# Spatial gating of a gMLP mixer done group by group between the chunks of the u projection

### What does this kernel compute?

```python
def chunk_gmlp(a_u, a_v, ln_g, ln_b, w_s, b_s):
    ...
    u = jax.nn.gelu(a_u)
    v = layernorm(jax.nn.gelu(a_v), ln_g, ln_b)
    vc = v.reshape(bt, t // ln, ln, A_GROUPS, A_GROUP_DIM)
    causal = jnp.tril(jnp.ones((ln, ln), dtype=bool))
    w = jnp.where(causal, w_s[:, :ln, :ln], 0.0).astype(v.dtype)
    bias = b_s[:, :ln].T[None, None, :, :, None].astype(v.dtype)
    s = jnp.einsum('gij,bcjgd->bcigd', w, vc) + bias
    return u * s.reshape(bt, t, A_WIDTH), v

def merge(a_out, o_c, o_s, o_w, g_br, g_a, g_b, w_pa, w_pb, w_o):
    ...
    y_a = jnp.einsum('btc,cd->btd', a_out, w_pa)
    m = jax.nn.sigmoid(g_a) * y_a + jax.nn.sigmoid(g_b) * y_b
    return jnp.einsum('btd,de->bte', m, w_o)
```

### Which lines change?

The position mixing is issued between the chunks of the u projection: after chunk 2 groups 0 and 1, after chunk 3 groups 2 and 3, after chunk 4 group 4, after chunk 5 group 5, after chunk 6 groups 6 and 7. A group is two column tiles in two PSUM banks, with two pairs of banks, so group g waits until group g - 2 has been gated (`after(pe, s.sp_done, g - 1)`). v is normalised by group of 256 columns over all three row tiles, in two `scalar_tensor_tensor` passes. The bias is added in place in PSUM. VectorE's order becomes: rest of the first slot of chunk 1, statistics, rest of its second slot, and then the normalisation, the rests and the gating in turn. TensorE no longer waits for the whole gating before the merge. The diff, without the lines that only define banks:

```diff
@@ -909,22 +909,20 @@
 
             loop(act, None, V_IT, v_act)
 
-            act.wait_ge(s.rstd_sq, 2)
-            A(rstd[:], mv[:, :, 1], ACT.Sqrt, bias=epsb[:, 0:1]).then_inc(s.rstd_sq, 1)
-
-            def u_act(i):
-                for b in range(2):
-                    more = not (isinstance(i, int) and i == U_IT - 1 and b == 1)
-                    if more:
-                        round_ahead(i + IT_U, b, 0)
-                    act.wait_ge(s.w_used, chunk_done(i + IT_U, b))
-                    A(uT[:, ds(i * 4 + 2 * b, 2), :], ps[:, 3 * b:3 * b + 2, 0:TOK], ACT.Gelu_apprx_tanh).then_inc(s.u_ev, 1)
-                    if more:
-                        round_ahead(i + IT_U, b, 1)
-
-            loop(act, None, U_IT, u_act, last=True)
-            act.wait_ge(s.v_ready, 1)
-            act.dma_start(o_vchunk[0].rearrange("b t c -> (b t) c"), v_tok[0:NS, 2, :]).then_inc(s.stores_a, 16)
+            def u_act(c):
+                i, b = c // 2, c % 2
+                if c < 2 * U_IT - 1:
+                    round_ahead(i + IT_U, b, 0)
+                if c == 0:
+                    act.wait_ge(s.rstd_sq, 2)
+                    A(rstd[:], mv[:, :, 1], ACT.Sqrt, bias=epsb[:, 0:1]).then_inc(s.rstd_sq, 1)
+                act.wait_ge(s.w_used, chunk_done(i + IT_U, b))
+                A(uT[:, 2 * c:2 * c + 2, :], ps[:, 3 * b:3 * b + 2, 0:TOK], ACT.Gelu_apprx_tanh).then_inc(s.u_ev, 1)
+                if c < 2 * U_IT - 1:
+                    round_ahead(i + IT_U, b, 1)
+                if c == 4:
+                    act.wait_ge(s.v_ready, AG)
+                    act.dma_start(o_vchunk[0].rearrange("b t c -> (b t) c"), v_tok[0:NS, 2, :]).then_inc(s.stores_a, 16)
 
 
             def w_rounded(n, u, out_turns=False):
@@ -933,10 +931,14 @@
                     return
                 round_slot(hi_slots(n, out_turns), u, n * 16 + (IT_M + 1) * 16)
 
-            act.wait_ge(s.sp_done, KT)
+            for c in range(2 * U_IT - 1):
+                u_act(c)
+            act.wait_ge(s.sp_full, AG)
             act.wait_ge(s.stores_a, 16 * N_STORES_A)
             w_rounded(0, 0)
             w_rounded(0, 1)
+            u_act(2 * U_IT - 1)
+            act.wait_ge(s.sp_done, AG)
             for half in range(2):
                 x_rounded(u_hi, uT, half)
                 w_rounded(0, 2 + half)
@@ -1452,39 +1454,67 @@
             for half in range(2):
                 evac(wsT[:, 4 * half:4 * half + 4, :], lambda p: p.rearrange("p (g i) -> p g i", g=4))
             evac(wssT, lambda p: p[0:NS, 0:256].rearrange("p (g i) -> p g i", g=AG))
-            dve.wait_ge(s.kv_ev_dve, T_V + 2 * V_IT)
-            for t in range(3):
-                for c in range(4):
-                    ins = V.bn_stats(bn[0:ROWS[t], t, c, :], v_tok[0:ROWS[t], t, c * 512:(c + 1) * 512])
-            link(ins)
-            for t in range(3):
-                ins = V.bn_aggr(mv[0:ROWS[t], t, :], bn[0:ROWS[t], t].rearrange("p c s -> p (c s)"))
-            link(ins)
-            dve.sem_inc(s.rstd_sq, 1)
+            def u_rests(c, rs=range(2)):
+                for r in rs:
+                    u = (2 * (c % 2) + 2 + r) % 4
+                    rest_slot(vu_hi, u, S_U + 2 * c + 2 + r + 1)
+
+            def v_statistics():
+                dve.wait_ge(s.kv_ev_dve, T_V + 2 * V_IT)
+                for t in range(3):
+                    for c in range(4):
+                        ins = V.bn_stats(bn[0:ROWS[t], t, c, :], v_tok[0:ROWS[t], t, c * 512:(c + 1) * 512])
+                link(ins)
+                for t in range(3):
+                    ins = V.bn_aggr(mv[0:ROWS[t], t, :], bn[0:ROWS[t], t].rearrange("p c s -> p (c s)"))
+                link(ins)
+                dve.sem_inc(s.rstd_sq, 1)
+
+            def v_normalise(g):
+                cols = slice(256 * g, 256 * (g + 1))
+                for t in range(3):
+                    r = ROWS[t]
+                    ins = V.scalar_tensor_tensor(out=v_tok[0:r, t, cols], in0=v_tok[0:r, t, cols], scalar=mv[0:r, t, 0:1], in1=ln_g[0:r, cols], op0=ALU.subtract, op1=ALU.mult)
+                link(ins)
+                for t in range(3):
+                    r = ROWS[t]
+                    ins = V.scalar_tensor_tensor(out=v_tok[0:r, t, cols], in0=v_tok[0:r, t, cols], scalar=rstd[0:r, t:t + 1], in1=ln_b[0:r, cols], op0=ALU.mult, op1=ALU.add)
+                ins.then_inc(s.v_ready, 1)
+
+            def gate_u(g):
+                dve.wait_ge(s.sp_full, g + 1)
+                dve.wait_ge(s.u_ev, g + 1)
+                for k in range(2):
+                    mixed = ps[:, sp_banks[g % 2][k], 0:TOK]
+                    ins = V.tensor_tensor(mixed, mixed, sbias[:, g, :], ALU.add)
+                link(ins)
+                for k in range(2):
+                    ins = V.tensor_tensor(uT[:, 2 * g + k, :], uT[:, 2 * g + k, :], ps[:, sp_banks[g % 2][k], 0:TOK], ALU.mult)
+                ins.then_inc(s.sp_done, 1)
+
+            u_rests(0, (0,))
+            v_statistics()
+            u_rests(0, (1,))
+            u_rests(1)
             dve.wait_ge(s.rstd_sq, 3)
             link(V.reciprocal(rstd[:], rstd[:]))
             dve.wait_ge(s.ln_in, 16 * (4 + DB))
-
-            for i in range(U_IT):
-                for b in range(2):
-                    if i < U_IT - 1 or b == 0:
-                        for r in range(2):
-                            rest_slot(vu_hi, (2 * b + 2 + r) % 4, S_U + 4 * i + 2 * b + 2 + r + 1)
-                    if i < 3:
-                        vt, r = v_tok[0:ROWS[i], i, :], ROWS[i]
-                        if b == 0:
-                            link(V.tensor_scalar(vt, vt, mv[0:r, i, 0:1], rstd[0:r, i:i + 1], ALU.subtract, ALU.mult))
-                        else:
-                            link(V.tensor_tensor(vt, vt, ln_g[0:r], ALU.mult))
-                            link(V.tensor_tensor(vt, vt, ln_b[0:r], ALU.add))
-            dve.sem_inc(s.v_ready, 1)
-
-            dve.wait_ge(s.u_ev, 2 * U_IT)
-            for k in range(KT):
-                dve.wait_ge(s.sp_full, k + 1)
-                t_ = sp_sum[:, (k % 2) * TOK:(k % 2) * TOK + TOK]
-                link(V.tensor_tensor(t_, ps[:, k % 2, 0:TOK], sbias[:, k // 2, :], ALU.add))
-                V.tensor_tensor(uT[:, k, :], uT[:, k, :], t_, ALU.mult).then_inc(s.sp_done, 1)
+            for g in range(4):
+                v_normalise(g)
+            u_rests(2)
+            for g in range(4, AG):
+                v_normalise(g)
+            u_rests(3)
+            gate_u(0)
+            gate_u(1)
+            u_rests(4)
+            gate_u(2)
+            gate_u(3)
+            u_rests(5)
+            gate_u(4)
+            u_rests(6)
+            gate_u(5)
+            gate_u(6)
 
 
             def w_rest(n, u, out_turns=False):
@@ -1494,6 +1524,7 @@
 
             w_rest(0, 0)
             w_rest(0, 1)
+            gate_u(7)
             for half in range(2):
                 x_rest(half + 8, u_lo, uT, u_hi, half)
                 w_rest(0, 2 + half)
@@ -2090,23 +2121,26 @@
             group([(g * NS, wss_raw[:, g, :]) for g in range(AG)])
             pe.wait_ge(s.v_ev, 2 * V_IT)
 
-            def u_(i):
-                for b in range(2):
-                    if not (isinstance(i, int)):
-                        pe.wait_ge(s.u_ev, i * 2 + (b - 1))
-                    split_cols_chunk(b, h_hi, h_lo, vu_hi, i * 4 + S_U, None)
-
-            loop(pe, None, U_IT, u_)
+            def spatial(g):
+                pe.wait_ge(s.v_ready, g + 1)
+                after(pe, s.sp_done, g - 1)
+                for k in range(2):
+                    bank, at = sp_banks[g % 2][k], (2 * g + k) * P
+                    for t in range(2):
+                        M(ps[:, bank, t * P:(t + 1) * P], v_tok[:, t, at:at + P], wsT[:, g, :], start=True, stop=True)
+                    ins = M(ps[:, bank, SEQ:TOK], v_tok[0:NS, 2, at:at + P], wssT[:, g, :], start=True, stop=True)
+                ins.then_inc(s.sp_full, 1)
+
+            mixed_after = {2: (0, 1), 3: (2, 3), 4: (4,), 5: (5,), 6: (6, 7)}
+            for c in range(2 * U_IT):
+                after(pe, s.u_ev, c - 1)
+                split_cols_chunk(c % 2, h_hi, h_lo, vu_hi, c // 2 * 4 + S_U, None)
+                if c == 2:
+                    pe.wait_ge(s.tp_free, tp[0])
+                    pe.wait_ge(s.kv_ev_dve, T_V + 2 * V_IT)
+                for g in mixed_after.get(c, ()):
+                    spatial(g)
             pe.wait_ge(s.u_ev, 2 * U_IT)
-            pe.wait_ge(s.v_ready, 1)
-            pe.wait_ge(s.tp_free, tp[0])
-            for k in range(KT):
-                after(pe, s.sp_done, k - 1)
-                g = k // 2
-                for t in range(2):
-                    M(ps[:, k % 2, t * P:(t + 1) * P], v_tok[:, t, k * P:(k + 1) * P], wsT[:, g, :], start=True, stop=True)
-                M(ps[:, k % 2, SEQ:TOK], v_tok[0:NS, 2, k * P:(k + 1) * P], wssT[:, g, :], start=True, stop=True).then_inc(s.sp_full, 1)
```

(3 more changed lines are left out.)

### What does the profiler show before the change?

How to read it: one execution, slowest core, us unless ns; L and a number is a source line. 1 busy time by engine, 2 the same in 40 slices (tenths; PEclk the granted TensorE clock), 3 DMA queues, 4 the chain that set the end, 5 groups by cost and what they waited for, 6 DMA issues and landing times.

```text
span 2049.5 us, 32212 instructions
## 1 busy us (share of the span) xinstructions
PE 1827.1 (89%) x12423; PEld 1629.3 (79%) x12423; DVE 1158.9 (57%) x1188; ACT 920.9 (45%) x1046; POOL 247.0 (12%) x246
## 2 busy tenths in 40 slices
PE   3999778989879999899999998995599999999981
PEld 3999668978659989799999998995477776666661
DVE  4342324537653465543335444435599999988875
ACT  4332123215343333233334333333388888888872
POOL 1000110010240000000000000000133333333320
PEclk9999698979989999699999999996699999999995
DMA  6554737440366535255555555463499999999974
GB/s 198 165 161 148 222 93 254 146 142 1 114 188 187 164 124 164 67 165 165 164 164 165 164 164 180 159 220 129 137 391 392 391 388 386 400 391 392 391 288 165
DMA packets 211788, 434.74 MB, mean 212 GB/s; under 512 B 16352, under 2 KB 172512, under 8 KB 184032
## 3 DMA queue, kind: packets, MB, share of 16 engines
q1 hardware_dynamic: 189936, 375.82, 51.8%
q0 software_dynamic: 16336, 47.01, 7.4%
q10 hardware_dynamic: 5440, 10.85, 1.7%
HBM read 432.44 MB, written 33.56 MB: 227 GB/s over the span
## 4 chain that ended last, share of the span: by engine, by line
PE 66%; DVE 12%; DMA 10%; issue 6%; ACT 5%; POOLq 0%; POOL 0%; DVEq 0%; SPq 0%; ACTq 0%
PE ps L1825 16%; PE ps L1826 16%; PE ps L1827 16%; DMA mem<-in_w_up 6%; DVE pair L1575 6%; ACT pair L993 3%; PE ps L2204 2%; PE ps L2205 2%; PE ps L1885 2%; PE ps L1930 1%; PE ps L1810 1%; PE ps L2107 1%; DVE xgT L1689 1%; DMA mem<-in_w_in 1%; PE ps L1944 1%
## 5 line engine op out<-in xcount | busy, mean ns | idle before, releaser
L1575 DVE TENSOR_TENSOR pair<-mem,pair 128x2048 fp32r<-128x2048 f32 x192 | 434.5, 2287 | 65.3 <-ACT pair L993 65.2
L993 ACT CAST pair<-mem 128x2048 fp32r<-128x2048 f32 x192 | 362.5, 1911 | 97.5 <-PE ps L2205 90.3
L1163 DVE TENSOR_TENSOR ring_lo<-mem,ring_hi 128x2048 fp32r<-128x2048 f32 x78 | 178.4, 2292 | 227.7 <-ACT ring_hi L757 226.3
L757 ACT CAST ring_hi<-mem 128x2048 fp32r<-128x2048 f32 x78 | 148.4, 1907 | 351.2 <-DMA mem<-in_w_in 262.8
L1827 PE MATMUL ps<-h_hi,ring_lo 128*128 128x288 f32 x1024 | 305.4, 298 | 0.0
L1827 PE MATMUL ps<-u_lo,ring_lo 128*128 128x288 f32 x896 | 266.7, 298 | 0.0
L2204 PE MATMUL ps<-pair,xgT 128*128 128x512 f32 x512 | 209.1, 408 | 5.3 <-DVE xgT L1689 5.2
L2205 PE MATMUL ps<-pair,xgT 128*128 128x512 f32 x512 | 201.9, 394 | 0.0
L1827 PEld LDWEIGHTS ps<-h_hi,ring_lo 128*128 128x128 f32 x1024 | 195.9, 191 | 0.0
L1825 PE MATMUL ps<-u_lo,ring_hi 128*128 128x288 f32 x608 | 184.4, 303 | 12.6 <-DVE ring_lo L1163 12.6
L1827 PEld LDWEIGHTS ps<-u_lo,ring_lo 128*128 128x128 f32 x896 | 170.4, 190 | 0.0
(11 more groups left out here) (388 smaller groups left out, 3892.9 us busy)
## 6 DMA issues: line engine op xcount, KB each, us to landing
mem<-in_w_in SPq DMA_DIRECT2D x104, 1024.0 KB, 5.1
mem<-in_w_gate SPq DMA_DIRECT2D x64, 1024.0 KB, 10.8
mem<-in_w_up SPq DMA_DIRECT2D x64, 1024.0 KB, 11.3
mem<-in_w_down SPq DMA_DIRECT2D x64, 1024.0 KB, 10.6
mem<-in_w_pa SPq DMA_DIRECT2D x16, 1024.0 KB, 5.4
mem<-in_w_pb SPq DMA_DIRECT2D x16, 1024.0 KB, 5.5
mem<-in_w_o SPq DMA_DIRECT2D x16, 1024.0 KB, 5.4
xt<-in_cache_k_cmp POOLq DMA_DIRECT2D x16, 256.0 KB, 3.5
```

The source lines that it names most:

```text
L757: ins = nc.scalar.copy(hi[:], ring[:, u, k0:k0 + hi.shape[1]])
L993: nc.scalar.copy(split[slot][:, 0], staging[q]).then_inc(done, 1)
L1163: ins = V.tensor_tensor(ring_lo[:, u, k], ring[:, u, k], hi[:].bitcast(F32), ALU.subtract)
L1575: V.tensor_tensor(split[slot][:, 1], staging[q], split[slot][:, 0].bitcast(F32), ALU.subtract).then_inc(done, 1)
```

### How long did it take before?

| what | value |
|---|---|
| time, median of 3 runs | 2042.08 us (2031.02 to 2043.89) |
| span of the profiled execution | 2049.5 us |
| busy share, whole span | TensorE 89%, VectorE 57%, ScalarE 45%, GpSimd 12% |
| u projection: first matmul | 726.77 us |
| u projection: end of last matmul | 831.26 us |
| merge: first matmul | 863.16 us |
| TensorE's granted clock, 727 to 730 us | 0.50 |
| the same, 730 to 733 us | 0.63 |
| the same, 733 to 736 and 740 to 760 us | 1.00 |
| the same, 832 to 834 us | 1.00 |
| the same, 837 to 857.8 us | 0.50 |
| the same, 866 to 869 us / 869 to 872 us | 0.54 / 1.00 |
| one bias add and one multiply of the spatial stage (128x288) | 0.46 us each |

### What was predicted before the run?

TensorE was taken to bound the stretch. Mixing 22, idle waits 25, half clock 10 and GELU 1, less 35 removed, gave at most +23 us; 21 was taken, so 2063 us, range 2046 to 2076.

### Did it help?

Slower: a run takes 1.4% more time than it did.

The changed kernel took 2066.74 us (median of 4 runs, 2063.76 to 2071.41), the kernel before 2040.47 us (4 runs, 2031.02 to 2043.89): a ratio of 1.014, 95% interval 1.0111 to 1.0169, so it is slower by 1.4%. The profiled execution spans 2061.9 us.

The account below looks back on a forecast made before the run.

Parts of the forecast that it names:

- spatial stage and restart gone: Between the u chunks and the merge, 31.9 us (831.3 to 863.2), mostly at half clock, would be removed.
- half clock at the start of the merge gone: Behind the spatial stage and restart, some 3 us of half clock would be removed.
- 16 column tiles mixed between chunks: Mixing moves between the u chunks: 1.06 us a tile at full clock, 1.71 at half, 17 to 27 us, say 22.
- wait for gating after chunk 3: Mixing of group 2 waits for group 0's gating, which stands behind the rest of chunk 4's second slot: 7 us idle.
- wait for gating after chunk 4: Mixing of group 4, behind chunk 4, waits in the same way as group 2: 7 us idle.
- wait for gating after chunk 6: Mixing of group 7, behind chunk 6, waits some 4.5 us after group 6.
- wait for the second slot of chunk 1: Statistics come after chunk 1's first rest, the square root before chunk 0's GELU and cast: chunk 1's second half 6.5 us late.
- half clock in the chunks behind the waits: Clock 0.5 for about 5 us after each of four idle stretches, 2.6 us each time, 10 us in all.
- wait for the last GELU: Before the merge's first chunk, about 0.8 us of GELU wait stays, counted as 1 us in the sum.
- The strongest case against: If the waits are hidden and mixing runs at full clock, the change saves 18 us, giving 2024 us.

### Why was the prediction right?

The forecast was 2063 us (2046 to 2076), slower because TensorE would now wait between the u chunks; 2066.74 us were measured against 2040.47 before. The main cause is these waits: TensorE stood 25.4 us for VectorE and ScalarE where it had run without a gap, nearly all of them in the four places that the forecast named, and the half clock behind the waits cost some 14 us more (7.9 in the chunks, about 6 in the mixing). With VectorE's order alone altered so that the gating of groups 0 to 5 stands ahead of the weight rests, the kernel took 2033.49 us, and with the statistics on VectorE and the square root on ScalarE also put first 2028.15 us, where the kernel before took 2036.61 us beside them, though the same mixing stayed in the same places.

The forecast's terms, and what each measured in the stretch from the u projection to the merge:

| term | forecast, us | measured, us |
|---|---|---|
| spatial stage and restart gone | -31.9 | -31.9 (831.24 to 863.16 in the kernel before) |
| half clock at the start of the merge gone | -3 | -2.05 (merge projections 418.67 to 416.62) |
| 16 column tiles mixed between chunks | +22 | +21.3 (six places: 3.8, 6.9, 3.5, 1.8, 1.9, 3.5) |
| wait for gating after chunk 3 | +7 | +6.6 |
| wait for gating after chunk 4 | +7 | +6.7 |
| wait for gating after chunk 6 | +4.5 | +4.9 |
| wait for the second slot of chunk 1 | +6.5 | +6.0 |
| a wait not foreseen, before chunk 3 | 0 | +1.1 (its rests stood behind the normalisation of four groups) |
| half clock in the chunks behind the waits | +10 | +7.9 (chunks of 15.0, 14.4 and 14.1 us, and half a chunk of 8.9, where a chunk takes 12.7) |
| wait for the last GELU | +1 | +0.7 |
| sum | +23 | +21.3 |

- **The gating waits.** VectorE takes its instructions in order. The forecast was that the gating of group 0, and so the mixing of group 2 in the same banks, would wait for the rest of a weight slot that cannot start until chunk 3 has been used up. Group 0's mixed tiles stood in PSUM by 774 us and the gating began at 793.21; of these 19 us VectorE worked until 787.38 on other things ahead of it, and the last 5.8 are the rests for chunk 4. Group 2's gating shows it more plainly: its tiles were mixed by 798.5, and it began at 821.20, though VectorE stood idle for some 18 us of that time before the rests for chunk 5. Moving six gating calls ahead of the rests, at four places, took the waits for gating from 18.3 to 0.9 us and the stretch from 159.9 to 130.0. The Trainium skill says in "PSUM — Partial Sum Buffer", section "Engine vs sequencer instructions", that VectorE's and ScalarE's queues are strict FIFO; this trace agrees, with these 18 us of idle time in front of work that was ready.
- **The statistics.** Their 7.2 us were put behind a rest that cannot start before half of chunk 0 has been used up. In the kernel before, VectorE did them in the 10.8 us (727.15 to 737.95) ahead of that rest. The square root stands before GELU and the cast on ScalarE, so one late result held up both of these engines, and TensorE waited 6.0 us. With the statistics and the square root alone put back in front, the stretch took 152.0 us instead of 159.9, and the kernel 2057.76 us.
- **The clock.** Its size was the term furthest off in microseconds: 7.9 us where 10 had been taken for four stretches of about 5 us at half clock. The stretches were 5 to 10 us long, but mixing ran first behind three of the waits and took part of the half clock, a share that the table counts in the mixing. The two together were forecast at 32 us and measured 29.2. That the 22 us for the mixing came out at 21.3 is partly luck: it was taken as the middle between 17 us at full clock and 27 at half, and half of the 16 tiles turned out to follow a wait. The Trainium skill, "TensorE: Matmul & The Clock Gate", Part 1, section "What's actually happening", holds that the idle state is the throttled one and activity releases it; the trace agrees: 0.50 behind every one of the four long waits, and 1.00 over 20 us at a time once they were gone. It does not tell the spatial stage of the kernel before, where TensorE was busy 25.63 of 26 us by the profile and the granted clock still stood at 0.50 from 837 to 857.8 us.
- **The other side.** The strongest case against was 2024 us if the waits were hidden and the mixing ran at full clock. It saw 18 us to gain. With the gating ahead of the rests and the statistics and square root first, the stretch and the merge together lost 16.4 us against the kernel before, so nearly all of it is there; of the time only 8.5 us came back, 2028.15 us against 2036.61. So the idea of the change is sound, and the order on VectorE and ScalarE is what made it slower.
- **What the sum does not hold.** The two stretches explain 21.5 of 26.3 us. The other 4.8 us lie within the interval of some 6 us to either side, but the three edited kernels are longer than their stretches make them by 5.6 to 8.0 us as well, and the cause is open.

### What carries over to other kernels?

When work is moved between the pieces of a dense stream, follow it on the engines that serve it, in their program order: an operation that has its inputs is late if it stands behind one that waits for the piece now running, and what waits for it then stops the stream. Put first what can run now and last what waits for the stream, and count each idle stretch on TensorE with the half clock behind it: here 25.4 us of waits cost some 39 us.

### What did the runs show of the hardware beyond that?

- The same mixing took 1.71 us a column tile in the kernel before, TensorE busy 25.63 of 26 us from 832 to 858, at a granted clock of 0.50 for most of it; four tiles in a row between u chunks took 0.97 us each at 1.00. So a stretch that the profile calls busy can cost nearly twice, and where the same matmuls stand decided it here; why the clock stayed low there was not tried.
- Adding the bias in place in PSUM took VectorE as long as adding it on the way from PSUM to SBUF: 0.456 us in place in the changed kernel, 0.458 us in the kernel before (128x288, median of 16 each).
